# Gate tiles, decode rows and attention chunks mixed finely on TensorE in a two-layer decoder step

## The chip, the core and the metric

The kernel runs on one core of a Trainium2 chip. A core has a matrix engine (TensorE; PE in the profile, with its weight loads as PEld), a vector engine (VectorE, DVE), an activation engine (ScalarE, ACT), a general one (GpSimd, POOL), a queue engine that here only starts transfers (SyncE, SP), and 16 DMA engines. Engines run their own instruction streams and wait for one another by semaphores. The metric is the device time of one launch in microseconds (us). The profile also lists the clock that TensorE was granted: 1.00 is 2.4 GHz and 0.50 is 1.2 GHz.

## The reference, cut to what matters

One inference step of a two-layer decoder on 272 prompt rows (16 learned tokens and 256 new ones) and 8 decode rows, 280 in all, 1024 features wide. Layer 0 mixes by pooling and a state-space scan and ends in a dense feed-forward. The change lies in layer 1, gated linear attention (4 heads, keys of 128, values of 256), before its out projection and the mixture of experts:

```python
proj = xn @ w_in                                   # q, k (512 each), v, g (1024 each)
# prompt rows: chunks, state S (128 x 256 per head) carried from one to the next
att = einsum('bhtk,bhsk,bhtsk->bhts', qc, kc, decay)
o   = einsum(qc * exp(bc), S) + einsum(att, vc)
S   = exp(blast) * S + einsum(kc * exp(blast - bc), vc)
# each of the 8 decode rows has a state of its own
S = exp(gt)[..., None] * S + kt[..., :, None] * vt[..., None, :]
o = einsum('bhk,bhkv->bhv', qt, S)
# both
o = rmsnorm(o, gla_norm) * silu(g)
h = h + o @ w_out
```

## The kernel before, in words

Features lie on the 128 partitions and the 280 rows along the free axis. The order of the work on every engine is written out by hand; nothing plans it, and semaphores alone tie the engines together.

The projection `w_in` makes 24 tiles of 128 features (`project_qkvg`, L1600): tiles 0 to 3 are q, 4 to 7 k, 8 to 15 v, and 16 to 23 the gate g. A tile is 24 matmuls of 280 columns: 8 steps of the contraction, each in three parts (L1429 to L1431), since each fp32 operand is split into a rounded high part and a low part. The split weights wait in SBUF (`w_hi`, `w_lo`), and so do the split inputs (`x_hi` in the buffer `sq`, `x_lo` in `xn`). ScalarE evicts a gate tile through Silu (L738).

For each decode row b the kernel makes the outer products of its keys and values on TensorE ("outer", L1638: 4 matmuls of 8 rows and 256 columns, one per head; the value rows are masked to row b by `value_row`, L733), VectorE adds them to the decayed state (L1181), POOL saves the state, and TensorE reads the row's output from it ("row output", L1626: 8 matmuls of one column). States pass through three buffers (`samp`). An fp32 matmul has two records in the trace, so 8 and 16 records there; each of the 24 of a tile has one. Transposes (L1619, L1662, L1672) have one too.

The prompt attention has 4 chunks of 68 rows. For a chunk TensorE makes the output (L1686 from the scores and the values, L1688 from the state), the next chunk's scores (L1654), the transposes of its values (L1662) and keys (L1672), and the state's update (L1695). ScalarE evicts outputs (L767) and values (L760); VectorE masks scores (L1196), copies keys (L1202) and updates the state S (L1217).

The order on TensorE is tiles 0 to 16, the transposes of the decode rows' keys and values, then for b = 0 to 7 a whole tile 17 + b (while there is one), outer(b), row output (b - 1), and then all the attention. Squares and their sums (L776, L1719) and the out projection (L1459) follow.

```python
for b in range(NSAMP):
    if 17 + b < 24:
        project_qkvg(17 + b)
    ...            # outer products of row b, 4 matmuls
    if b:
        sample_output(b - 1)
sample_output(NSAMP - 1)
...
for c in range(NCH):
    chunk_output(c)
    if c + 1 < NCH:
        scores(c + 1)
        value_rows(c + 1)
    state_update(c)
    if c + 1 < NCH:
        key_rows(c + 1)
```

Of the kernel before, what the change touches and what calls it, by code (L numbers as in the profile page):

```python
# [13 lines left out]
P = 128  # L14
# [11 lines left out]
H = 4  # L26
# [49 lines left out]
GATED0 = 4  # L76

# [18 lines left out]
def build(nc, xT_d, vecs_d, cst_d, sel_d, s5p_d, h0_d, bcmp_d, ccmp_d, cblk_d, past_d, wpool_d, main_d,  # L96
# [3 lines left out]
    with ctx:  # L100
# [35 lines left out]
        def region(*shape, rows=P):  # L136
# [6 lines left out]
            if len(shape) == 3:  # L143
# [57 lines left out]
        vblk = work[0:NSAMP, at[0]:at[0] + 2 * H * DV].rearrange("p (n v) -> p n v", n=2)  # L201
# [11 lines left out]
        rms = gx  # L213
        assert at[0] <= W - TAIL - DC * NE, at[0]
# [72 lines left out]
        def unit_slot(n):  # L287
# [38 lines left out]
        vblk_ready, outer_done, samp_ready, so_done, so_copied = (  # L326
            sem(n) for n in ("vblk_ready", "outer_done", "samp_ready", "so_done", "so_copied"))
# [54 lines left out]
        def _(sp):  # L382
# [92 lines left out]
        def _(pool):  # L475
# [28 lines left out]
            def save_sample(b):  # L504
                pool.wait_ge(samp_ready, b + 1)
                pool.dma_start(glas_d[:, b], samp[:, b % NBUF]).then_inc(samp_saved[b % NBUF], 16)
# [18 lines left out]
        def _(act):  # L525
# [210 lines left out]
            for o in range(16, 24):  # L736
                act.wait_ge(dense_done, DB + o + 1)
                nc.scalar.activation(gS[:, o - 16, :], banks[(DB + o) % 2][:, 0:T], ACT.Silu).then_inc(q_copied, 1)  # L738
                if o == 16:
                    act.wait_ge(str_done, 3)  # L740
                    nc.scalar.copy(ktokS, pairs[0][0:NSAMP, 0, :]).then_inc(str_copied, 1)
                    nc.scalar.copy(vtokS[:, 0:512], pairs[0][0:NSAMP, 1, :]).then_inc(str_copied, 1)
                    nc.scalar.copy(vtokS[:, 512:1024], pairs[1][0:NSAMP, 0, :]).then_inc(str_copied, 1)
                    act.wait_ge(str_copied, 3)
                value_row(o - 16)
                if o in (16, 19, 21):
                    for n in ((0, 1, 2), (3, 4), (5, 6, 7))[(16, 19, 21).index(o)]:
# [3 lines left out]
            act.wait_ge(so_done, NSAMP)  # L751
            nc.scalar.copy(oT[:, :, NPROMPT:T],
                           pairs[2][:, 1, 0:DC * NSAMP].rearrange("p (b a) -> p a b", a=DC)).then_inc(so_copied, 1)

            def values_as_rows(c):
                act.wait_ge(vtr_done, c + 1)
                if c >= 2:
                    act.wait_ge(kv_done, 2 * (c - 1))
                for u in range(2):
                    last = nc.scalar.copy(vtok[c % 2][:, u * 512:(u + 1) * 512], pairs[0][0:CH, u, :])  # L760
                last.then_inc(vtr_copied, 1)

            values_as_rows(0)
            for c in range(NCH):
# [4 lines left out]
                last.then_inc(o_copied, 1)  # L769
                if c + 1 < NCH:  # L770
                    values_as_rows(c + 1)
            act.wait_ge(so_copied, 1)
# [105 lines left out]
        def _(dve):  # L878
# [294 lines left out]
            for b in range(NSAMP):  # L1173
                if b < NSUB + 3:
                    decayed(b)
                if b == 0:
                    dve.wait_ge(egs_ready, 1)
                dve.wait_ge(samp_loaded[b % NBUF], 16 * (b // NBUF + 1))
                dve.wait_ge(outer_done, b + 1)
                for h in range(H):  # L1180
                    last = v.scalar_tensor_tensor(samp[:, b % NBUF, h, :], samp[:, b % NBUF, h, :], egS[:, h, b:b + 1],  # L1181
                                                  pairs[b % 2][:, h // 2, (h % 2) * DV:(h % 2 + 1) * DV],
                                                  ALU.mult, ALU.add)
                last.then_inc(samp_ready, 1)
            dve.wait_ge(dec_exp, NSUB + 4)
# [231 lines left out]
        def _(pe):  # L1417
# [183 lines left out]
            def project_qkvg(o):  # L1601
                bank_free(DENSE_IN_O + o)
                pe.wait_ge(w_lo_ready, ROUNDS * BODY + o // 2 + 1)
                for k in range(DC):
                    if o == 0:
                        pe.wait_ge(x_lo_ready, DC + k + 1)
                    last = split_product(banks[(DENSE_IN_O + o) % 2][:, 0:T], o // 2, DC * (o % 2) + k,
                                         x_hi[:, k, :], x_lo[:, k, :], k == 0, k == DC - 1)
                last.then_inc(dense_done, 1)

            for o in range(17):
                project_qkvg(o)

            pe.wait_ge(q_copied, 16)
            for part in range(3):
# [4 lines left out]
                last.then_inc(str_done, 1)  # L1620

            def sample_output(b):

                pe.wait_ge(samp_ready, b + 1)
                for k in range(DC):
                    last = mm(pairs[2][:, 1, b * DC + k:b * DC + k + 1],  # L1626
                              samp[:, b % NBUF, k // VC, (k % VC) * P:(k % VC + 1) * P],
                              qT[:, k // VC, NPROMPT + b:NPROMPT + b + 1], start=True, stop=True)
                last.then_inc(so_done, 1)

            for b in range(NSAMP):
                if 17 + b < 24:
                    project_qkvg(17 + b)
# [386 lines left out]
```

## Time and profile before

| | |
|---|---|
| median of 3 runs | 997.28 us (996.67 to 1001.85) |
| the profiled execution | 995.13 us, of it 993.3 us from the first to the last instruction |
| TensorE busy | 889.0 us, 89% of the span |
| VectorE, ScalarE, GpSimd busy | 548.8, 441.2, 229.3 us |
| mean granted clock of TensorE | 0.890 |
| tiles 17 to 23 and the decode rows | 455.16 to 519.86 us |
| the prompt attention | 519.86 us to the first sum of squares at 581.88 us |

The span is what the engines' rows cover; the execution's own time is 1.8 us longer. A share of busy time says little by itself: an engine can be busy all the time and do its work at half its clock, and the profile has a row for the clock beside the busy shares.

### The profile page before, as it was taken

The page shows a single profiled execution, that of the slowest core. Times are in us where ns is not written, and L with a number is a line of the kernel's source. Part 1 is how long each engine was busy: PE and PEld are TensorE (multiplying, and loading weights), DVE is VectorE, ACT ScalarE, POOL GpSimd, SP SyncE. Part 2 cuts the span into 40 slices and gives each one's busy share as a digit, 9 for nine tenths or more (in the row PEclk, how much of TensorE's full clock was granted, in tenths as well). Part 3 has the DMA queues.
Part 4 walks back from the last instruction along what each step waited for, and adds up shares of the span by engine and source line. Part 5 has one row for each costly group of instructions (what it writes and reads, how often), then busy time and mean ns, then how long its engine had stood idle before and what let it go on. Part 6 is the DMA issues. An engine that isn't in the chain of part 4 may idle for free.

```text
span 993.3 us, 12516 instructions
## 1 busy us (share of the span) xinstructions
PE 889.0 (89%) x5107; PEld 798.7 (80%) x5107; DVE 548.8 (55%) x735; ACT 441.2 (44%) x626; POOL 229.3 (23%) x77
## 2 busy tenths in 40 slices
PE   5799977999986995999999989679999999999984
PEld 3688757999986993899988868676888888888863
DVE  6998134319733005772321251447869869869853
ACT  4818333324331333647511121225757657656742
POOL 4000052758754756385100000000000000000000
PEclk9977997999997997999875569759999999999987
DMA  9219151444343443353530002807779779769501
GB/s 344 86 43 61 43 211 52 167 170 172 133 178 112 167 171 135 104 210 124 171 106 1 1 21 75 329 2 251 272 259 354 291 270 366 276 250 376 187 1 46
DMA packets 39751, 163.56 MB, mean 165 GB/s; under 512 B 12616, under 2 KB 13912, under 8 KB 32144
## 3 DMA queue, kind: packets, MB, share of 16 engines
q1 hardware_dynamic: 30608, 151.65, 42.0%
q0 software_dynamic: 2528, 9.06, 2.7%
q10 hardware_dynamic: 6560, 2.08, 2.6%
q8 instruction: 38, 0.62, 0.3%
q14 instruction: 17, 0.14, 0.1%
HBM read 156.56 MB, written 6.22 MB: 164 GB/s over the span
## 4 chain that ended last, share of the span: by engine, by line
PE 69%; DVE 11%; issue 10%; POOL 5%; ACT 3%; DMA 1%; DVEq 0%; POOLq 0%; ACTq 0%
PE pair L1429 7%; PE pair L1431 7%; PE pair L1430 7%; PE pair L1787 6%; PE pair L1793 5%; PE pair L1788 5%; POOL w_lo L492 5%; PE pair L1459 4%; PE pair L1817 3%; PE pair L1821 3%; PE pair L1818 3%; PE pair L1767 2%; DVE xn L896 2%; PE pair L1626 2%; PE pair L1638 2%
## 5 line engine op out<-in xcount | busy, mean ns | idle before, releaser
L492 POOL TENSOR_TENSOR w_lo<-ring,w_hi 128x2048 fp32r<-128x2048 f32 x45 | 208.6, 4640 | 167.1 <-ACT w_hi L653 167.1
L1315 DVE TENSOR_TENSOR m_lo<-ring,m_hi 128x1792 fp32r<-128x1792 f32 (+1 forms) x120 | 193.5, 1649 | 47.3 <-ACT m_hi L803 46.7
L803 ACT CAST m_hi<-ring 128x1792 fp32r<-128x1792 f32 (+1 forms) x120 | 165.7, 1395 | 88.9 <-PE pair L1793 50.8
L1429 PE MATMUL pair<-x_hi,w_hi 128*128 128x280 f32 x544 | 163.6, 301 | 14.6 <-DVE x_lo L1114 13.4
L1431 PE MATMUL pair<-x_hi,w_lo 128*128 128x280 f32 x544 | 162.3, 298 | 0.0
L1430 PE MATMUL pair<-x_lo,w_hi 128*128 128x280 f32 x544 | 162.2, 298 | 0.0
L1429 PEld LDWEIGHTS pair<-x_hi,w_hi 128*128 128x128 f32 x544 | 106.5, 196 | 16.3 <-issue 15.4
L653 ACT CAST w_hi<-ring 128x2048 fp32r<-128x2048 f32 x45 | 85.6, 1904 | 66.8 <-PE pair L1431 66.8
L1430 PEld LDWEIGHTS pair<-x_lo,w_hi 128*128 128x128 f32 x544 | 106.2, 195 | 0.0
L1431 PEld LDWEIGHTS pair<-x_hi,w_lo 128*128 128x128 f32 x544 | 106.0, 195 | 0.0
L1787 PE MATMUL pair<-m_hi,xg_hi 128*128 128x448 f32 x256 | 95.5, 373 | 1.4 <-issue 1.4
L1788 PE MATMUL pair<-m_hi,xg_lo 128*128 128x448 f32 x256 | 94.7, 370 | 0.0
L903 DVE TENSOR_TENSOR xT<-xT,pair 128x280 f32<-128x280 f32 (+1 forms) x24 | 10.6, 440 | 119.9 <-PE pair L1431 67.3
L1459 PE MATMUL pair<-work,ring 128*128 128x280 f32 (+1 forms) x256 | 59.7, 394 | 4.5 <-DVE work L1235 3.9
L1793 PE MATMUL pair<-m_lo,xg_hi 128*128 128x448 f32 x256 | 63.5, 370 | 0.0
L1429 PE MATMUL pair<-h_hi,w_hi 128*128 128x280 f32 x176 | 52.4, 298 | 11.5 <-DVE h_lo L1127 11.5
L1459 PEld LDWEIGHTS pair<-work,ring 128*128 128x128 f32 x256 | 48.3, 190 | 15.9 <-DVE work L1235 3.3
L1787 PEld LDWEIGHTS pair<-m_hi,xg_hi 128*128 128x128 f32 x256 | 48.6, 190 | 8.4 <-issue 4.1
L1788 PEld LDWEIGHTS pair<-m_hi,xg_lo 128*128 128x128 f32 x256 | 48.7, 190 | 4.4
L1793 PEld LDWEIGHTS pair<-m_lo,xg_hi 128*128 128x128 f32 x256 | 48.6, 190 | 4.4
L1431 PE MATMUL pair<-h_hi,w_lo 128*128 128x280 f32 x176 | 52.1, 296 | 0.0
L1430 PE MATMUL pair<-h_lo,w_hi 128*128 128x280 f32 x176 | 52.1, 296 | 0.0
(315 smaller groups left out, 1497.3 us busy)
## 6 DMA issues: line engine op xcount, KB each, us to landing
ring<-in_main SPq DMA_DIRECT2D x58, 1024.0 KB, 4.8
ring<-in_up SPq DMA_DIRECT2D x64, 896.0 KB, 6.2
ring<-in_down SPq DMA_DIRECT2D x56, 512.0 KB, 5.6
work<-in_sgla POOLq DMA_DIRECT2D x8, 512.0 KB, 4.8
out_glas<-work POOLq DMA_DIRECT2D x8, 512.0 KB, 2.9
xT<-in_xT SPq DMA_DIRECT2D x1, 1120.0 KB, 5.5
out_yT<-xn ACTq DMA_DIRECT2D x8, 132.0 KB, 2.1
work<-in_cblk SPq DMA_DIRECT2D x1, 512.0 KB, 11.5
```

What stands on the lines that cost most here:

```text
L492: nc.gpsimd.tensor_tensor(w_lo[i % 3][:, :, :], ring[:, i % RAW, :].rearrange("p (t m) -> p t m", m=P), w_hi[i % 3][:, :, :].bitcast(F32), ...
L653: nc.scalar.copy(w_hi[i % 3][:, :, :], ring[:, i % RAW, :].rearrange("p (t m) -> p t m", m=P)).then_inc(w_hi_ready, 1)
L803: nc.scalar.copy(m_hi[n % NHI][:, 0:size], ringf[:, at_:at_ + size]).then_inc(hi_ready, 1)
L1315: v.tensor_tensor(m_lo[:, at_:at_ + size], ringf[:, at_:at_ + size], m_hi[n % NHI][:, 0:size].bitcast(F32), ALU.subtract).then_inc(lo_read ...
L1429: mm(out, wh, hi, start=start, stop=False)
L1430: mm(out, wh, lo, start=False, stop=False)
L1431: return mm(out, wl, hi, start=False, stop=stop)
L1459: last = mm(banks[d % 2][:, c0:T], slot(n)[:, (tile + k) % UT, :], rhs[:, k, c0:], start=(k == 0), stop=(k == kc - 1))
L1787: mm(pairs[x][:, u, 0:HW], xg_hi[:, k, c], w, start=(k == 0), stop=False)
L1788: mm(pairs[x][:, u, 0:HW], xg_lo[:, k, c], w, start=False, stop=False)
L1793: last = mm(pairs[x][:, u, 0:HW], xg_hi[:, k, c], m_lo[:, first:first + HW], start=False, stop=(k == DC - 1))
L1817: mm(pairs[2][:, u, :], hG_hi[:, f, :], w, start=(f == 0), stop=False)
```

## The change

The same matmuls, copies and vector operations are done in another order, and some buffers move.

- Gate tiles 16 to 20 are issued in four parts of 6 matmuls. Between the parts of tile 17 + b (b = 0 to 3) stand halves of outer(b) and of row output (b - 1).
- Only decode rows 0 to 3 (`EARLY`) come ahead of the attention. Rows 4 to 7 come one per chunk, outer products in two halves around the value transposes and the state update, the row's output at the chunk's end.
- Gate tiles 21 to 23 (after `G_LATE` = 20) come one each in chunks 0 to 2, a part behind every second output block.
- The mask for row b is now put on the keys (`key_row`, 512 columns) and no longer on the values (1024 columns). VectorE takes a row's state in two halves. ScalarE copies the decode rows' keys and values ahead of gate tile 16, and evicts the late gate tiles and the transposed values half by half between the chunks.
- Since the split inputs in `sq` and `xn` are now needed during the attention, the transposed values move to slot 3 of the weight ring, the attention's output to `vT`, and the gated output to `xn`; the masked keys lie in `gx`. Outputs of decode rows and scores share a bank (`SO` = 272). SP has one wait more ahead of the first expert weights that use slot 3.

```diff
+EARLY, G_LATE, SO = 4, 20, 272
...
-        oT = xn
-        vtok = [sq[0:CH, 0:4, :].rearrange("p a b -> p (a b)")[:, 0:H * DV],
-                sq[0:CH, 4:8, :].rearrange("p a b -> p (a b)")[:, 0:H * DV]]
-        oG = vT
+        oT = vT
+        vtok = [ring[0:CH, 3, n * H * DV:(n + 1) * H * DV] for n in range(2)]
+        oG = xn
...
                         wait_split(s)
+                        if s == 3:
+                            sp.wait_ge(kv_done, 2 * NCH)
...
-            def value_row(b):
+            def key_row(b):
 
                 if b >= 2:
-                    act.wait_ge(outer_done, b - 1)
-                nc.scalar.activation(vblk[:, b % 2], vtokS, ACT.Copy,
-                                     scale=cst[0:NSAMP, C_ID + b:C_ID + b + 1]).then_inc(vblk_ready, 1)
+                    act.wait_ge(outer_done, 2 * (b - 1))
+                nc.scalar.activation(kblk[:, b % 2], ktokS, ACT.Copy,
+                                     scale=cst[0:NSAMP, C_ID + b:C_ID + b + 1]).then_inc(kblk_ready, 1)
...
+            def sample(b, u):
+                if u == 0:
+                    dve.wait_ge(samp_loaded[b % NBUF], 16 * (b // NBUF + 1))
+                dve.wait_ge(outer_done, 2 * b + u + 1)
+                kv = pairs[b % 2][:, u, :] if b < EARLY else pairs[0][:, 1, :]
...
                 for h in range(H):
+                    if h % 2 == 0:
+                        sample(EARLY + c, h // 2)
                     dve.wait_ge(kv_done, 2 * c + h // 2 + 1)
...
+            def project_qkvg(o, part=None):
+                out = (banks[(DENSE_IN_O + o) % 2] if o <= G_LATE else pairs[0][:, 1, :])[:, 0:T]
...
+                for k in range(DC) if part is None else range(2 * part, 2 * part + 2):
...
+            for b in range(EARLY):
+                project_qkvg(17 + b, 0)
+                outer(b, 0)
+                project_qkvg(17 + b, 1)
+                outer(b, 1)
+                project_qkvg(17 + b, 2)
+                if b:
+                    sample_output(b - 1, 0)
+                project_qkvg(17 + b, 3)
+                if b:
+                    sample_output(b - 1, 1)
...
+                    if k % VC and G_LATE + 1 + c < 24:
+                        project_qkvg(G_LATE + 1 + c, h)
...
             for c in range(NCH):
+                b = EARLY + c
                 chunk_output(c)
                 if c + 1 < NCH:
                     scores(c + 1)
-                    value_rows(c + 1)
-                state_update(c)
+                outer(b, 0)
+                if c + 1 < NCH:
+                    value_rows(c + 1, 0)
+                state_update(c, 0)
+                outer(b, 1)
+                if c + 1 < NCH:
+                    value_rows(c + 1, 1)
+                state_update(c, 1)
                 if c + 1 < NCH:
                     key_rows(c + 1)
+                sample_output(b, 0)
+                sample_output(b, 1)
```

On TensorE, between a decode row and the next tile, the order before was a whole tile (its last rows here), the row's outer products, and the output of the row before:

```order
L1429 MATMUL pair<-x_hi,w_hi_58 128x280
L1430 MATMUL pair<-x_lo,w_hi_58 128x280
L1431 MATMUL pair<-x_hi,w_lo_61 128x280
L1638 MATMUL pair<-work 128x256 x4
L1626 MATMUL pair<-work 128x1 x8
```

Now (L1460 to L1462 are the tile's matmuls, L1688 the outer products, L1667 the row output) the same place reads as follows, from the second half of outer(1) on:

```order
L1688 MATMUL pair<-work 128x256 x2
L1460 MATMUL pair<-x_hi,w_hi_56 128x280
L1461 MATMUL pair<-x_lo,w_hi_56 128x280
L1462 MATMUL pair<-x_hi,w_lo_59 128x280
L1460 MATMUL pair<-x_hi,w_hi_56 128x280
L1461 MATMUL pair<-x_lo,w_hi_56 128x280
L1462 MATMUL pair<-x_hi,w_lo_59 128x280
L1667 MATMUL pair<-work 128x1 x4
```

Where 24 matmuls of a tile stood in a row, 6 stand now before another kind of matmul comes; only at the turn from tile 17 to tile 18, where there is no row output yet, are there 18.

On TensorE, from one chunk's output to the next one's (chunk 1 to chunk 2), the order before was scores, values' transposes, state update, keys' transposes:

```order
L1654 MATMUL pair<-work 17x17 x4
L1654 MATMUL pair<-work 34x17 x4
L1654 MATMUL pair<-work 51x17 x4
L1654 MATMUL pair<-work 68x17 x4
L1662 MATMUL pair<-cst,work 68x128 x8
L1695 MATMUL pair<-sq,work 128x256 x4
L1672 MATMUL pair<-cst,work 68x128 x4
```

Now (L1713 scores, L1688 outer products, L1723 and L1733 transposes, L1762 state update, L1667 row output, L1749 and L1751 the next chunk's output):

```order
L1713 MATMUL pair<-work 68x17 x4
L1688 MATMUL pair<-work 128x256 x2
L1723 MATMUL pair<-cst,work 68x128 x4
L1762 MATMUL pair<-ring,work 128x256 x2
L1688 MATMUL pair<-work 128x256 x2
L1723 MATMUL pair<-cst,work 68x128 x4
L1762 MATMUL pair<-ring,work 128x256 x2
L1733 MATMUL pair<-cst,work 68x128 x4
L1667 MATMUL pair<-work 128x1 x8
L1749 MATMUL pair<-work,ring 128x68
L1751 MATMUL pair<-work 128x68
```

Here a decode row's outer products and its output have come in; the tile's parts of this chunk all stand in its output block, two blocks apart.

## Rows read from the trace of the kernel before

**Rows 1.** Page, part 1 (busy us, share of the span, instructions); part 2's TensorE row.
```profile
PE 889.0 (89%) x5107; PEld 798.7 (80%) x5107; DVE 548.8 (55%) x735; ACT 441.2 (44%) x626; POOL 229.3 (23%) x77
...
PE   5799977999986995999999989679999999999984
```

**Rows 2.** Windows: stretch, its us, each engine's busy us (instructions), PEclk, DMA share, GB/s.
```profile
455.16:519.86 64.70, 64.05 (x363) 58.10 (x361) 22.53 (x40) 29.39 (x35) 14.20 (x15) 0.81 0.37 127
519.86:581.88 62.02, 59.76 (x322) 52.38 (x322) 11.88 (x37) 7.98 (x20) 0.00 (x0) 0.50 0.00 1
540.00:545.00 5.00, 5.00 (x26) 5.00 (x25) 0.00 (x0) 0.00 (x0) 0.00 (x0) 0.50 0.01 3
595.00:600.00 5.00, 5.00 (x23) 4.28 (x23) 0.82 (x2) 0.42 (x1) 0.00 (x0) 1.00 0.00 0
```

**Rows 3.** Windows within the decode rows.
```profile
466.00:468.00 2.00, 2.00 (x10) 1.48 (x10) 0.04 (x1) 2.00 (x3) 1.00 (x1) 1.00 0.00 0
476.00:477.00 1.00, 1.00 (x10) 1.00 (x10) 0.99 (x3) 1.00 (x2) 0.10 (x1) 1.00 0.71 111
478.00:480.00 2.00, 2.00 (x11) 2.00 (x10) 0.00 (x0) 0.89 (x1) 0.00 (x0) 0.50 0.92 281
482.00:484.00 2.00, 2.00 (x14) 1.54 (x12) 0.58 (x2) 0.82 (x1) 0.00 (x0) 1.00 0.03 12
485.00:488.00 3.00, 3.00 (x14) 3.00 (x15) 1.27 (x2) 0.00 (x0) 1.06 (x2) 0.50 0.47 178
512.00:516.00 4.00, 4.00 (x18) 3.32 (x17) 2.17 (x5) 0.00 (x0) 0.53 (x1) 0.51 0.33 131
```

**Rows 4.** Timeline, TensorE: start, us, line, shapes, records; a decode row at clock 1.00.
```profile
467.79 1.95 PE L1626 MATMUL pair<-work 128*128 128x1 f32 x16
469.60 0.37 PE L1429 MATMUL pair<-x_hi,w_hi 128*128 128x280 f32 x1
469.81 0.28 PE L1430 MATMUL pair<-x_lo,w_hi 128*128 128x280 f32 x1
...
472.50 0.29 PE L1430 MATMUL pair<-x_lo,w_hi 128*128 128x280 f32 x1
472.63 0.29 PE L1431 MATMUL pair<-x_hi,w_lo 128*128 128x280 f32 x1
472.85 1.99 PE L1638 MATMUL pair<-work 8*128 8x256 f32 x8
```

**Rows 5.** Timeline, TensorE: outer(0), and a tile from clock 0.50 to 1.00.
```profile
459.15 2.09 PE L1638 MATMUL pair<-work 8*128 8x256 f32 x8 [0.65 <-ACT work L733]
461.17 0.60 PE L1429 MATMUL pair<-x_hi,w_hi 128*128 128x280 f32 x1
461.57 0.43 PE L1430 MATMUL pair<-x_lo,w_hi 128*128 128x280 f32 x1
...
463.91 0.43 PE L1431 MATMUL pair<-x_hi,w_lo 128*128 128x280 f32 x1
464.14 0.38 PE L1429 MATMUL pair<-x_hi,w_hi 128*128 128x280 f32 x1
464.36 0.29 PE L1430 MATMUL pair<-x_lo,w_hi 128*128 128x280 f32 x1
```

**Rows 6.** Chain that ended last: start, us, what; TensorE's pieces at either clock.
```profile
474.84 1.88 PE pair L1626 x16
513.09 6.92 PE pair L1626 x32
522.61 2.66 PE pair L1654 x32
549.97 3.43 PE pair L1695 x8
```

**Rows 7.** Lines of ScalarE and VectorE in 519.86 to 581.88.
```profile
L760 ACT COPY sq<-pair 68x512 f32<-68x512 f32 x8 | 4.3, 582 | 13.6 <-PE pair L1662 13.6
L1217 DVE SCALAR_TENSOR_TENSOR work<-work,pair 128x256 f32<-128x256 f32 x12 | 5.2, 478 | 16.4 <-PE pair L1695 16.4
```

More of the change, by code:

```diff
@@ L213, in build @@
         rms = gx
+        kblk = gx.rearrange("p a b -> p (a b)")[0:NSAMP, 0:2 * H * P].rearrange("p (n d) -> p n d", n=2)
         assert at[0] <= W - TAIL - DC * NE, at[0]
@@ L1600, in _ @@
                    ).then_inc(gk_done, 1)
[L1601 to L1604, printed above, removed]
+            def project_qkvg(o, part=None):
+                out = (banks[(DENSE_IN_O + o) % 2] if o <= G_LATE else pairs[0][:, 1, :])[:, 0:T]
+                if not part and o <= G_LATE:
+                    bank_free(DENSE_IN_O + o)
+                    pe.wait_ge(w_lo_ready, ROUNDS * BODY + o // 2 + 1)
+                elif not part:
+                    pe.wait_ge(samp_ready, 2 * (EARLY - 1 + o - G_LATE - 1) if o > G_LATE + 1 else 2 * (EARLY - 1))
+                    pe.wait_ge(w_lo_ready, ROUNDS * BODY + o // 2 + 1)
+                for k in range(DC) if part is None else range(2 * part, 2 * part + 2):
                     if o == 0:
                         pe.wait_ge(x_lo_ready, DC + k + 1)
-                    last = split_product(banks[(DENSE_IN_O + o) % 2][:, 0:T], o // 2, DC * (o % 2) + k,
+                    last = split_product(out, o // 2, DC * (o % 2) + k,
                                          x_hi[:, k, :], x_lo[:, k, :], k == 0, k == DC - 1)
-                last.then_inc(dense_done, 1)
-            for o in range(17):
+                if part is None or part == 3:
+                    last.then_inc(dense_done, 1)
+            for o in range(16):
                 project_qkvg(o)
+            project_qkvg(16, 0)
+            project_qkvg(16, 1)
             pe.wait_ge(q_copied, 16)
@@ L1620, in _, with sample_output @@
                 last.then_inc(str_done, 1)
[L1622 to L1626, printed above, removed]
+            project_qkvg(16, 2)
+            project_qkvg(16, 3)
+            def sample_output(b, u):
+                if u == 0:
+                    pe.wait_ge(samp_ready, 2 * b + 2)
+                for k in range(4 * u, 4 * u + 4):
+                    last = mm(pairs[2][:, 1, SO + b * DC + k:SO + b * DC + k + 1],
@@ L1627, in sample_output @@
                               samp[:, b % NBUF, k // VC, (k % VC) * P:(k % VC + 1) * P],
                               qT[:, k // VC, NPROMPT + b:NPROMPT + b + 1], start=True, stop=True)
[L1629 to L1633, printed above, removed]
[L1634 to L1640 removed]
+                if u:
+                    last.then_inc(so_done, 1)
@@ new lines, in outer @@
+            def outer(b, u):
+                pe.wait_ge(kblk_ready, b + 1)
+                if b < EARLY:
+                    if b >= 2:
+                        pe.wait_ge(samp_ready, 2 * (b - 1))
+                    out = pairs[b % 2][:, u, :]
+                else:
+                    out = pairs[0][:, 1, :]
+                    if u == 0 and b - EARLY + G_LATE + 1 < 24:
+                        pe.wait_ge(q_copied, b - EARLY + G_LATE + 2)
+                    else:
+                        pe.wait_ge(samp_ready, 2 * b + u)
+                for i in range(2):
+                    h = 2 * u + i
+                    last = mm(out[:, i * DV:(i + 1) * DV], kblk[:, b % 2, h * P:(h + 1) * P],
+                              vtokS[:, h * DV:(h + 1) * DV], start=True, stop=True)
+                last.then_inc(outer_done, 1)
@@ L1656, in scores, with value_rows @@
                     last.then_inc(att_done, 1)
-            def value_rows(c):
-                if c:
-                    pe.wait_ge(vtr_copied, c)
-                for k in range(DC):
-                    last = nc.tensor.transpose(pairs[0][0:CH, k // 4, (k % 4) * P:(k % 4 + 1) * P],
-                                               vT[:, k, c * CH:(c + 1) * CH], ident)
+            def value_rows(c, u):
+                if c + u:
+                    pe.wait_ge(vtr_copied, 2 * c + u)
+                else:
+                    pe.wait_ge(samp_ready, 2 * (EARLY - 1))
+                for k in range(4):
+                    last = nc.tensor.transpose(pairs[0][0:CH, 0, k * P:(k + 1) * P],
+                                               vT[:, 4 * u + k, c * CH:(c + 1) * CH], ident)
                 last.then_inc(vtr_done, 1)
@@ L1682, in chunk_output @@
                     pe.wait_ge(S_ready, H * c)
+                else:
+                    pe.wait_ge(samp_ready, 2 * EARLY)
                 for k in range(DC):
@@ L1689, in chunk_output, with state_update @@
                                   start=False, stop=True)
-                last.then_inc(o_done, 1)
-            def state_update(c):
-                pe.wait_ge(ktr_copied, c + 1)
-                for h in range(H):
+                    if k == DC - 1:
+                        last.then_inc(o_done, 1)
+                    if k % VC and G_LATE + 1 + c < 24:
+                        project_qkvg(G_LATE + 1 + c, h)
+            def state_update(c, u):
+                if u == 0:
+                    pe.wait_ge(ktr_copied, c + 1)
+                for h in (2 * u, 2 * u + 1):
                     last = mm(banks[h // 2][:, (h % 2) * DV:(h % 2 + 1) * DV], ketok[:, h * P:(h + 1) * P],
```

94 lines of the change are left out of this document (52 added, 42 removed).

## The prediction

> **What bounds the kernel now.** I read the page's busy times first [rows 1]: TensorE works for 89% of the span, the next engine for 55%, and in the six slices (447 to 596 us) where the changed part lies TensorE shows 9 tenths and once 8. So the question there is not who waits, but at which clock TensorE works, and that is in windows. They cut the part in two [rows 2]: 455.16 to 519.86 us (tiles 17 to 23 and the eight decode rows) with a mean clock of 0.81, and 519.86 to 581.88 us (the attention) at 0.50 throughout. In the second, TensorE is busy for 59.76 of 62.02 us; ScalarE has 7.98 and VectorE 11.88 us of work. The two windows of 5 us inside it show 5.00 busy of 5.00 at 0.50, while the out projection, also 5.00 of 5.00, has 1.00 at 595. Both parts are bound by TensorE, and much of them by its lower level, 1.2 GHz.
>
> What the level costs is read from like pieces. The 24 matmuls of a tile follow each other every 0.13 us at 1.00 (472.50 to 472.63) [rows 4] and every 0.235 us at 0.50 (461.57 to 463.91 are ten steps) [rows 5]. A row output of 16 records takes 1.88 us at 1.00 and 6.92 / 2 = 3.46 us at 0.50 [rows 6]. Eight records with 256 columns take 1.92 us at 1.00 (outer products, 472.85 with its tail taken off) [rows 4]; the trace has none of these wholly at 0.50, and I take the state update, 8 records of 256 columns too, 3.43 us [rows 6]. So everything here takes about 1.8 times as long at the lower level.
>
> What TensorE did before the clock moved is in the windows of the decode rows [rows 3]. It was 1.00 at 466 to 468 and still at 476 to 477, two rows long, with whole tiles between outer products and row outputs; it was 0.50 at 478 to 480, back at 482, 0.50 again at 485 to 488 and from 512 on, where two rows stand without a whole tile between them. The return that can be seen instruction by instruction, at 464.14, came 13 matmuls into an unbroken tile that had begun at the lower level [rows 5]. In all of 519.86 to 581.88 us, where there is no tile, the clock did not come back once [rows 2].
>
> **The change part by part.** No arithmetic goes or comes except the mask, which ScalarE now puts on 512 columns and no longer on 1024. Everything else is a move, so the sum is made of three things: which level each piece gets, how often TensorE turns from one kind of matmul to another, and what waits.
>
> *Turns.* From the last tile matmul to the outer products is 0.22 us where 0.13 is usual, and from the first tile matmul behind a row output to the second 0.21 [rows 4]: 0.09 and 0.08 us at 1.00. At 0.50 the second is 461.17 to 461.57, 0.40 for 0.235 [rows 5]; with 0.10 for the other, a pair costs 0.17 us at the upper level and 0.27 at the lower. A decode row had one pair and has four. Tile 16 adds one. Each late tile has four pairs.
>
> *Decode rows 0 to 3 at the upper level.* A row with its tile, outer products and row output is 24 x 0.13 + 1.92 + 1.88 + 4 x 0.17 = 7.6 us; row 0 has no row output and two pairs, 5.4 us. From 455.3 (tile 17 at 455.16 and one pair for tile 16) row 1 starts at 460.7, row 2 at 468.3, row 3 at 475.9, and TensorE would be through at 483.5. At the lower level a row is 24 x 0.235 + 3.43 + 3.46 + 4 x 0.27 = 13.6 us, 6.0 more.
>
> *Where the clock falls.* The mixture per row is that of before, only finer, and in before it was held for two rows at the longest [rows 3]. I take the same here: rows 1 and 2 at 1.00, a fall at about 476, row 3 at 0.50. That ends the decode rows at 483.5 + 6.0 = 489.5.
>
> *From there on, all at 0.50.* The clock came back behind 13 tile matmuls in an unbroken run [rows 5]; after row 0 the changed order has no run of more than 6, and in each chunk the tile's parts stand between output matmuls, which before never had 1.00. So I take the lower level to the end of the stage. The attention itself is 62.0 us [rows 2]. To it come three tiles (3 x 5.64 = 16.9), four outer products (4 x 3.43 = 13.7), five row outputs (rows 3 to 7, 5 x 3.46 = 17.3) and 12 pairs of turns (3.2): 51.1 us. Off goes what the added matmuls fill of TensorE's idle 62.02 - 59.76 = 2.26 us; I take 2. The stage ends at 489.5 + 62.0 + 51.1 - 2 = 600.6 us, against 581.88: 18.7 later. The bounds for the fall: at the latest in the stretch without tiles that comes with keys, values, row 3's output and the first scores (none lost in row 3, and part of that stretch still at 1.00, about 4 us): 8.7 later than before. At the earliest in row 0, as in before at 461, with rows 1 to 3 at 13.6: 18.7 + 12 = 31 later, and up to 33 with part of row 0.
>
> *ScalarE and VectorE.* Per chunk ScalarE gets a gate tile's eviction and a mask more, under 2 us by its eviction of 512 columns in 0.58, and VectorE four state updates of 0.48 each [rows 7], against a chunk of some 29 us on TensorE. What they had per chunk was 7.98 / 4 and 11.88 / 4 us of 62.02 / 4 = 15.5 [rows 2]. The second half of the outer products waits for VectorE's first half, since both go through one bank, but four transposes and half an update, 1.3 us even at 1.00 (an estimate: half of 3.43 at 1.88 / 3.46, and as much again halved for the transposes), stand in between, and half a row's state is 0.96 us. I cost these at nothing; if the cover fails, four waits of under 1 us, 4 us in all. The last row's output now stands behind the last state update; it is in the five counted. SP's new wait is for the last state update, ahead of the first weights into slot 3, but those queue behind weights that wait for the out projection anyhow; nothing. POOL's saves and loads keep their distance of three buffers and get more time each.
>
> The sum: 995.13 us for the profiled execution, 18.7 more, with nothing changed after the stage: 1013.8, about 1014 us. The profiled execution was 2.15 us below the median of 997.28; against the median it is 1.7% slower.
>
> **The rivals.**
>
> *The clock holds (faster).* If the finer mixture keeps 1.00 from 464 to the end of the stage, the attention takes 62.0 x 1.88 / 3.46 = 33.7, three tiles 9.4, four outer products 7.7, five outputs 9.4, turns 2.0: from 483.5 that is 62.2, an end at 545.7 and 959 us. If it holds or returns in two chunks out of four, each saves some 13 us of the forecast, and with row 3 it comes to 1014 - 26 - 6 = 982. It decides as soon as one chunk with a tile runs at 1.00. For it: no wait and no long run of one-column matmuls in the decode rows, and stretches at 1.00 with the same content in before [rows 3]. Against it: at a chunk's turn there are row output, keys' transposes and output matmuls without a tile, and the attention gave 0.50 over all its 62 us with such matmuls [rows 2]. The Trainium skill ("TensorE: Matmul & The Clock Gate", "Why this matters for your kernels") says that a TensorE kept continuously busy comes to its full clock and stays there; by that rule this rival would be the likeliest, at 959. The trace disagrees: 5.00 us busy of 5.00 at 0.50 [rows 2], so the measurement decides. The same page ("LDWEIGHTS (loading the stationary operand)") gives weight loads a rate at 1.2 GHz whatever the array does; by it, matmuls of one column would gain nothing from the clock and this rival would be worth only its tiles. They go from 3.46 to 1.88 us [rows 6], so the price above stands. Chance 13%.
>
> *A late fall, and a return within chunk 0 (same).* Fall at the latest bound (8.7 later), and the tile in chunk 0, whose parts have only half as many output matmuls between them as in chunks 1 and 2, brings the clock back for the rest of that chunk, 5 us: 999. For it: the four parts of tile 21 lie within some 10 us. Against: no run over 6. Chance 13%.
>
> *The early fall (slower still).* In before the clock had fallen by 461.17, behind a wait of 0.65 us for ScalarE and outer(0) [rows 5]. Now ScalarE's copies come ahead of gate tile 16 and the wait should go; if it stays, the fall comes there and nothing brings the clock back: 1026 to 1028. Chance 17%; the forecast with a fall in rows 1 to 3 or just behind has 57%.
>
> **How the numbers follow.** The forecast's own range is 1004 (latest fall) to 1026. Between runs of one kernel 0.5% (5 us) is about what can be told from no change. The range reaches down to 994, short of the chunks at 1.00, and up to 1028: 86% by these cases, less for what I have not thought of. Faster by over 0.5%: 13%. Within: 13%. Slower: 57 + 17 = 74%.
>
> **What would show it right or wrong.** Right: a clock row at 1.00 for the first rows, at 0.50 from somewhere between 461 and 490 until the first sums of squares, tile matmuls at 0.235 us in the chunks, a chunk with a tile of 28 to 30 us, and a stage end near 600. Wrong: tile matmuls at 0.13 us in chunks 1 or 2; a chunk under 20 us; or TensorE idle behind VectorE or ScalarE for over 1 us per chunk.

## The result, and the profile after

The changed kernel takes 1023.71 us (median of 4 runs, 1023.09 to 1025.26) against 996.97 us for the kernel before: 1.0244 times as long, 95% interval 1.0195 to 1.0294. It is slower, by 26.7 us. The profiled execution took 1023.09 us, 27.96 more than that of before.

The page's busy times, to be held against [rows 1]:

```profile
PE 917.5 (90%) x5107; PEld 819.6 (80%) x5107; DVE 547.3 (54%) x735; ACT 438.5 (43%) x626; POOL 229.3 (22%) x77
```

TensorE's records are as many as before, and it is busy for 28.5 us more; VectorE and ScalarE are busy for 1.5 and 2.7 us less. The windows of the changed part (columns: stretch, its length, busy time and instructions of PE, PEld, DVE, ACT and POOL, TensorE's granted clock, DMA share, GB/s) answer to [rows 2, 3]:

```profile
455.00:461.00 6.00, 5.04 (x29) 3.87 (x28) 0.00 (x0) 5.88 (x9) 3.31 (x1) 1.00 0.52 175
461.00:465.00 4.00, 4.00 (x19) 3.73 (x18) 2.60 (x5) 3.96 (x7) 0.00 (x0) 0.57 0.35 145
465.00:468.00 3.00, 3.00 (x15) 2.06 (x14) 2.14 (x6) 2.28 (x2) 1.25 (x1) 1.00 0.00 0
468.00:519.00 51.00, 50.17 (x223) 45.28 (x223) 10.50 (x20) 14.10 (x19) 6.99 (x8) 0.50 0.21 73
519.00:523.00 4.00, 4.00 (x45) 3.23 (x45) 1.27 (x6) 0.57 (x2) 0.00 (x0) 0.93 0.00 0
523.00:615.00 92.00, 90.90 (x375) 76.65 (x374) 21.01 (x51) 12.59 (x28) 3.72 (x7) 0.50 0.11 41
```

TensorE hardly waits here, and nearly all of it runs at 1.2 GHz: 50.17 of 51 us and 90.90 of 92 us busy at 0.50. Before had 0.81 up to 519.86 us. Instruction by instruction (columns of the timeline: start, length, engine, line, operation, shapes, and in brackets the idle time ahead and what ended it):

```profile
457.60 1.13 PE L1688 MATMUL pair<-work 8*128 8x256 f32 x4 [0.96 <-ACT work L737]
461.18 0.32 PE L1460 MATMUL pair<-x_hi,w_hi 128*128 128x280 f32 x1
461.53 0.44 PE L1462 MATMUL pair<-x_hi,w_lo 128*128 128x280 f32 x1
...
468.14 0.42 PE L1462 MATMUL pair<-x_hi,w_lo 128*128 128x280 f32 x1
...
469.06 1.70 PE L1667 MATMUL pair<-work 128*128 128x1 f32 x8
...
475.41 2.07 PE L1688 MATMUL pair<-work 8*128 8x256 f32 x4
482.67 1.70 PE L1667 MATMUL pair<-work 128*128 128x1 f32 x8
489.02 1.22 PE L1688 MATMUL pair<-work 8*128 8x256 f32 x2
...
533.05 0.67 PE L1749 MATMUL pair<-work,ring 68*128 68x68 f32 x2
561.82 0.67 PE L1749 MATMUL pair<-work,ring 68*128 68x68 f32 x2
...
609.96 1.30 PE L1797 MATMUL pair<-sq,cst 128*128 128x280 f32 x2 [1.10 <-ACT sq L798]
```

The first outer product still waits for ScalarE's masked keys, 0.96 us where before waited 0.65 [rows 5]. The clock falls at 461.3 (tile matmuls from 0.13 us apart to 0.23), comes back at about 464.7 behind 18 tile matmuls in a row (the last two parts of tile 17 and the first of tile 18, since row 0 has no row output), and falls again at 468.1, ahead of the first row output (469.06). From there a row takes 489.02 - 475.41 = 13.6 us and chunk 1, from its first output matmul to that of chunk 2, 28.8 us. Only some 3.4 us from 519.3, behind the four parts of tile 21, are at 1.00 again. The stage ends with the first sum of squares at 609.96, 28.1 us after the 581.88 of before; that is all of the difference.

### The profile page after: what moved, and what is told of

The parts are those of the page before. It is cut to its first block, busy times and chain, and to the rows that moved or that the text cites. A ratio compares the mean times of both kernels' runs of the same rounds, so it can differ in the third digit from the quotient of the medians.

```text
span 1021.3 us, 12526 instructions
## 1 busy us (share of the span) xinstructions
PE 917.5 (90%) x5107; PEld 819.6 (80%) x5107; DVE 547.3 (54%) x735; ACT 438.5 (43%) x626; POOL 229.3 (22%) x77
## 4 chain that ended last, share of the span: by engine, by line
PE 70%; issue 10%; DVE 8%; ACT 5%; POOL 5%; DMA 1%; DVEq 0%; POOLq 0%; ACTq 0%
PE pair L1460 8%; PE pair L1461 7%; PE pair L1462 7%; PE pair L1865 5%; PE pair L1866 5%; PE pair L1871 5%; POOL w_lo L496 5%; PE pair L1490 5%; PE pair L1895 3%; PE pair L1688 3%; PE pair L1899 3%; PE pair L1896 3%; PE pair L1667 2%; PE pair L1845 2%; DVE xn L918 2%
## 5 line engine op out<-in xcount | busy, mean ns | idle before, releaser
L1460 PE MATMUL pair<-x_hi,w_hi 128*128 128x280 f32 x544 | 170.3, 313 | 14.6 <-DVE x_lo L1136 13.4
L1462 PE MATMUL pair<-x_hi,w_lo 128*128 128x280 f32 x544 | 166.2, 306 | 0.0
L1461 PE MATMUL pair<-x_lo,w_hi 128*128 128x280 f32 x544 | 166.2, 306 | 0.0
L1460 PEld LDWEIGHTS pair<-x_hi,w_hi 128*128 128x128 f32 x544 | 109.8, 202 | 19.8 <-issue 18.9
L1461 PEld LDWEIGHTS pair<-x_lo,w_hi 128*128 128x128 f32 x544 | 110.1, 202 | 0.0
L1462 PEld LDWEIGHTS pair<-x_hi,w_lo 128*128 128x128 f32 x544 | 109.8, 202 | 0.0
L1490 PE MATMUL pair<-xn,ring 128*128 128x280 f32 (+1 forms) x256 | 64.8, 414 | 9.4 <-DVE xn L1266 4.1
L1490 PEld LDWEIGHTS pair<-xn,ring 128*128 128x128 f32 x256 | 50.7, 201 | 22.8 <-issue 5.8
L1460 PE MATMUL pair<-h_hi,w_hi 128*128 128x280 f32 x176 | 52.3, 297 | 11.5 <-DVE h_lo L1149 11.5
L1462 PE MATMUL pair<-h_hi,w_lo 128*128 128x280 f32 x176 | 52.1, 296 | 0.0
```

Source lines behind the costliest of these rows:

```text
L1460: mm(out, wh, hi, start=start, stop=False)
L1461: mm(out, wh, lo, start=False, stop=False)
L1462: return mm(out, wl, hi, start=False, stop=stop)
L1490: last = mm(banks[d % 2][:, c0:T], slot(n)[:, (tile + k) % UT, :], rhs[:, k, c0:], start=(k == 0), stop=(k == kc - 1))
```

## The experiments

My theory is that the clock level which TensorE is granted decides the time, and that matmuls which stream few columns or use few rows of the array let it fall, or keep it down, although TensorE is busy; of the two, only the columns were varied. The rivals are the added turns between kinds of matmul; the placement as such, rows and tiles inside the chunks with their waits; and, for the place of the first fall, the mixture against the wait for ScalarE. Each time stands beside runs of the kernel before on the same chip.

**Parts or placement.** The first kernel keeps the changed placement and has whole tiles; the second keeps the placement of before and has tiles 17 to 23 in parts.

```diff
-                project_qkvg(17 + b, 0)
-                outer(b, 0)
-                project_qkvg(17 + b, 1)
+                project_qkvg(17 + b)
+                outer(b, 0)
                 outer(b, 1)
-                project_qkvg(17 + b, 2)
...
-                    if k % VC and G_LATE + 1 + c < 24:
-                        project_qkvg(G_LATE + 1 + c, h)
+                if G_LATE + 1 + c < 24:
+                    project_qkvg(G_LATE + 1 + c)
```

> The changed kernel with its placement kept (four rows and three tiles over the chunks), but every tile whole again: ahead of its row's outer products in rows 0 to 3, behind the eight output matmuls in a chunk. Theory (which clock level TensorE is granted decides, and runs of 24 tile matmuls bring the upper level back): tile matmuls at 0.13 us in most rows and in some chunks, the stage ends near 570, about 983 us. Rival turns: only the 21 pairs of turns that the parts added go, 0.17 to 0.27 us each, 4 to 6 us: 1018 to 1020. Rival placement (rows in the chunks wait for VectorE and ScalarE through one bank): no change, 1022 to 1026.

```diff
             for b in range(NSAMP):
-                if 17 + b < 24:
-                    project_qkvg(17 + b)
+                tile_part(b, 0)
...
                 for h in range(H):
                     last = mm(pairs[b % 2][:, h // 2, ...
+                    if h == 1:
+                        tile_part(b, 1)
```

> The kernel before, with all eight rows ahead of the attention, but tiles 17 to 23 in four parts between the halves of the outer products and of the row outputs. Theory: without a run of 24 tile matmuls the upper level is lost early and does not return, the eight rows take 13.6 us each, about 1025 us (1018 to 1032). Rival turns: 7 tiles with 3 more pairs, 0.17 to 0.27 us each, 3.6 to 5.7 us more: 1001 to 1003. Rival placement: as before, 996 to 998.

Whole tiles: 999.46 us (10 runs), ratio to before 1.0014 (0.999 to 1.0037), some 24 us below the changed kernel. Parts alone: 1030.04 us, ratio 1.0324 (1.0295 to 1.0353). So the parts cost time, and neither the turns (4 to 6 us) nor the placement explains it: with whole tiles the placement is as fast as before. The first windows are of whole tiles, the second of parts alone:

```profile
455.00:470.00 15.00, 15.00 (x106) 13.46 (x104) 5.41 (x11) 14.80 (x20) 5.89 (x2) 1.00 0.40 141
470.00:519.86 49.86, 48.57 (x262) 43.60 (x261) 14.15 (x31) 15.55 (x22) 8.04 (x10) 0.60 0.25 86
519.86:588.00 68.14, 67.19 (x340) 59.79 (x340) 13.66 (x36) 6.66 (x16) 2.66 (x5) 0.60 0.12 46
```

```profile
473.00:618.00 145.00, 142.84 (x630) 122.97 (x628) 30.57 (x70) 25.68 (x41) 10.34 (x14) 0.51 0.14 48
```

With whole tiles the clock averages 0.60 where the changed kernel had 0.50, but I had expected 983: more of the chunks was to come back. Neither run is pure. Whole tiles also hide the wait at the first outer product, worth some 11 us by the third group below; parts alone lengthen it to 2.98 us, since a quarter of a tile no longer covers ScalarE's copies. Purer is to hold whole tiles against the parts without that wait (third group): 1.0014 (0.999 to 1.0037) and 1.0185 (1.017 to 1.02) of before, each beside runs of before on its own chip. So the parts cost some 17 us of the change's 27, and the wait the rest.

**Columns.** Here order, count and waits stay. A row output's matmul reads its query column 128 times and writes 128 columns, of which the first is the result.

```diff
-                    last = mm(pairs[2][:, 1, SO + b * DC + k:SO + b * DC + k + 1],
+                    last = mm(pairs[2][:, 1, SO + b * DC + k:SO + b * DC + k + 128],
                               samp[:, b % NBUF, k // VC, (k % VC) * P:(k % VC + 1) * P],
-                              qT[:, k // VC, NPROMPT + b:NPROMPT + b + 1], start=True, stop=True)
+                              bc(qT[:, k // VC, NPROMPT + b:NPROMPT + b + 1], [P, 128]), start=True, stop=True)
```

> The changed kernel with one edit: each matmul of a row output reads its query column 128 times (moving operand of 128 columns, all the same column) and writes 128 columns, of which the first is used and the others are overwritten or left. Count, order and waits are unchanged. Theory: a one-column record takes 0.11 us at 1.00 and 0.21 at 0.50, and I expect the same of 128 columns; but with columns streaming through the array the upper level is held or comes back: the stage ends near 551 (545 to 565), about 965 us. Rivals turns and placement: nothing changes, 1022 to 1026. If a matmul of 128 columns is dearer (up to 0.05 us more per record, 128 records): 1030.

The same edit in the kernel before, where the outputs begin at column 0:

```diff
-                    last = mm(pairs[2][:, 1, b * DC + k:b * DC + k + 1],
+                    last = mm(pairs[2][:, 1, b * DC + k:b * DC + k + 128],
```

> The kernel before with the same one edit, row outputs with 128 moving columns instead of one. Theory: the decode rows stay at the upper level, and the attention begins there: 970 to 985 us, 978 likeliest. Rivals turns and placement: no change, 996 to 998; dearer matmuls: up to 1003.

The changed kernel with wide row outputs: 975.32 us, ratio to before 0.9785 (0.9759 to 0.9811), 48 us below the changed kernel, though 10 above the 965 that I had forecast. Before with them: 983.89 us, 0.9863 (0.9837 to 0.9889). A row output and five windows of the first, then two of the second:

```profile
477.13 1.05 PE L1667 MATMUL pair<-work 128*128 128x128 f32 x8
...
467.00:470.00 3.00, 3.00 (x15) 2.71 (x14) 0.87 (x2) 0.00 (x0) 3.00 (x1) 0.61 0.00 0
470.00:473.00 3.00, 3.00 (x23) 3.00 (x21) 0.00 (x0) 1.36 (x2) 1.85 (x3) 0.82 0.39 154
464.00:500.00 36.00, 35.17 (x274) 31.25 (x273) 13.52 (x29) 17.31 (x23) 8.25 (x8) 0.95 0.30 103
508.00:536.00 28.00, 28.00 (x247) 25.59 (x246) 6.71 (x20) 4.42 (x10) 1.06 (x2) 0.99 0.18 57
536.00:558.00 22.00, 21.02 (x98) 16.70 (x96) 7.41 (x17) 2.26 (x8) 1.59 (x3) 0.69 0.18 73
```

```profile
464.00:517.00 53.00, 52.17 (x380) 47.13 (x378) 22.67 (x45) 23.20 (x28) 11.47 (x14) 0.98 0.38 130
517.00:570.00 53.00, 51.93 (x266) 45.37 (x265) 10.30 (x31) 6.34 (x16) 0.00 (x0) 0.50 0.00 1
```

Eight records with 128 columns take 1.05 us at 1.00; one-column records take 1.88 us for 16 [rows 6], so hardly less. What the columns bring is the level: 0.95 and 0.99 where the changed kernel had 0.50, with its parts, turns and placement in place. This falsifies turns and placement as the cause. It also shows where the columns act: the falls at 461 and just before 468 are there with wide row outputs too, the second ahead of any row output, but the clock is back at 471, where with one column it stayed at 0.50 until 519. Stretches at 0.50 are left from 501 to 508, 536 to 542 and 550 to 556. In the kernel before the rows are held at 0.98, but the attention, which has no row output, stays at 0.50. With wide row outputs the changed order is even the faster one, by 0.9% (975.32 against 983.89 us): from the end of chunk 0 to the outputs of chunk 2, with tiles and row outputs in between, it has 0.99 where the attention of before stays at 0.50.

**The wait at the first outer product.** ScalarE's exponential for the decode decays, with its table load, goes ahead of tile 15's eviction, so that the copies of keys and values come earlier. TensorE's order is untouched.

```diff
             for o in range(16):
+                if o == 15:
+                    act.wait_ge(dec_arg, 1)
+                    nc.scalar.activation(egS, gx[:, :, NPROMPT:T], ACT.Exp).then_inc(egs_ready, 1)
                 act.wait_ge(dense_done, DB + o + 1)
...
-            act.wait_ge(dec_arg, 1)
-            nc.scalar.activation(egS, gx[:, :, NPROMPT:T], ACT.Exp).then_inc(egs_ready, 1)
```

> The changed kernel with ScalarE's exponential for the decode decays (and its table load) moved ahead of tile 15's eviction, so that its copies of the decode keys and values come about 1.5 us earlier. TensorE's order is unchanged; the wait of 0.96 us at the first outer product should go. Theory A (that wait brought the first fall at 461.3): the upper level lasts through rows 1 and 2, to about 476, two rows at 6.0 us each are saved: about 1011. Theory B (the mixture of parts, outer products of 8 rows and one-column matmuls brings the fall with or without a wait): a fall still before 470, at most the wait and a stretch of some us are saved: 1018 to 1023.

It took 1015.79 us (1012.55 to 1023.5), ratio 1.0193 (1.0111 to 1.0276). With so wide an interval I ran it a second time, beside the unedited changed kernel:

> The changed kernel a second time, beside the next one on the same chip, to see what of its first fall repeats. Theory A (the wait of 0.96 us brings the first fall): a fall near 461 again and 1022 to 1026. Theory B (the mixture does it, and small shifts in time decide where): the fall can also lie at 468 to 476, and runs spread over 1010 to 1026.

> The changed kernel without the wait at the first outer product, a second time. Theory A: a fall near 476 to 478 again, two rows more at the upper level, 8 to 12 us below the changed kernel of the same call: 1012 to 1016. Theory B: the same spread as the changed kernel, less at most 1 to 2 us for the wait.

The changed kernel: 1024.79 us, ratio 1.029 (1.0273 to 1.0306). Without the wait: 1013.84 us, 1.0185 (1.017 to 1.02). The intervals are apart, and the wait of 0.96 us costs 11 us. First the changed kernel, then without the wait:

```profile
458.28 1.12 PE L1688 MATMUL pair<-work 8*128 8x256 f32 x4 [0.96 <-ACT work L737]
...
461.00:464.00 3.00, 3.00 (x15) 2.67 (x15) 0.92 (x1) 2.97 (x5) 0.00 (x0) 0.67 0.69 289
464.00:470.00 6.00, 6.00 (x30) 4.79 (x28) 4.58 (x11) 3.96 (x4) 2.56 (x1) 0.78 0.00 0
470.00:518.00 48.00, 47.17 (x209) 42.28 (x209) 9.74 (x18) 13.43 (x17) 5.69 (x8) 0.50 0.23 77
```

```profile
455.00:473.00 18.00, 17.86 (x109) 14.50 (x108) 6.81 (x15) 16.12 (x20) 8.50 (x4) 1.00 0.33 121
482.00:506.00 24.00, 23.17 (x121) 21.73 (x121) 5.00 (x10) 2.17 (x4) 1.06 (x2) 0.50 0.13 44
512.00:599.00 87.00, 86.28 (x366) 73.51 (x364) 17.10 (x44) 8.20 (x19) 3.72 (x7) 0.50 0.12 43
```

Without the wait 1.00 lasts to about 475 us (478 in the first run of it), two rows longer; then everything is as in the changed kernel. Theory A holds, with a reserve: of four profiles with this wait and the changed order (the two above, wide row outputs, and wide chunk outputs below) three fell before 464, and one kept 1.00 to 472. The wait makes the early fall likely, not certain. All 14 profiles of this document say the same: of the nine in which TensorE waits 0.65 us or more for ScalarE ahead of the first outer product, eight show a fall between 460 and 464 us; of the five in which it doesn't, none shows one before 470.

**Columns of the chunk outputs.** Their 68 columns are read twice, 136 in all; the second copy falls where the next output goes, or nowhere.

```diff
-                    out = pairs[1][:, k // 4, (k % 4) * CH:(k % 4 + 1) * CH]
-                    last = mm(out, vtok[c % 2][:, k * P:(k + 1) * P], attS[:, c % 2, h, :], start=True, stop=(c == 0))
+                    out = pairs[1][:, k // 4, (k % 4) * CH:(k % 4 + 2) * CH].rearrange("p (n s) -> p n s", n=2)
+                    last = mm(out, vtok[c % 2][:, k * P:(k + 1) * P],
+                              bc(attS[:, c % 2, h, :].unsqueeze(1), [CH, 2, CH]), start=True, stop=(c == 0))
...
-                        last = mm(out, S[:, h, (k % VC) * P:(k % VC + 1) * P], qe[:, h, c * CH:(c + 1) * CH],
+                        last = mm(out, S[:, h, (k % VC) * P:(k % VC + 1) * P],
+                                  bc(qe[:, h, c * CH:(c + 1) * CH].unsqueeze(1), [P, 2, CH]),
```

Alone, in the changed kernel:

> The changed kernel with only the chunk outputs widened, from 68 to 136 moving columns (the same columns twice); row outputs keep one column. Theory (level): the decode rows stay as they were, but the chunks with a tile get the upper level for long stretches: 985 to 1005, about 995. Rival that only one-column matmuls matter: 1022 to 1027 (136 columns may take 0.014 us more a record at 0.50, 112 records).

It took 1010.05 us, ratio 1.0144 (1.0065 to 1.0223), where I had forecast 995. Its first window and those of chunks 0 and 1:

```profile
455.00:470.00 15.00, 14.04 (x89) 11.49 (x89) 4.34 (x9) 14.82 (x19) 5.01 (x2) 1.00 0.41 141
512.00:524.00 12.00, 12.00 (x85) 10.20 (x84) 2.25 (x8) 1.66 (x4) 0.00 (x0) 0.78 0.00 0
536.00:542.00 6.00, 6.00 (x67) 5.75 (x65) 0.00 (x0) 1.08 (x3) 0.00 (x0) 0.97 0.00 0
```

The outputs with a tile between them come back to 0.97, so one-column matmuls are not the only ones that count. This is also the profile in which the decode rows kept 1.00 until 472, ahead of any chunk output, but its trace tells the two apart. From the first outer product to the first chunk output it takes 49.7 us where the changed kernel took 52.7, and from there to the first sum of squares 84.5 where that took 99.7. So most of the gain is the chunks'. In the kernel before, with wide row outputs, the edit is cleaner:

> The kernel before with row outputs of 128 and chunk outputs of 136 moving columns. Theory (level): the attention, which with wide row outputs alone was at 0.50 from 517 on, keeps or regains 1.00 in a part of it: 965 to 980, about 972. Rival: the chunk outputs make no difference there, since transposes, scores and state updates stand between them: 983 to 986.

It took 971.23 us, ratio 0.9758 (0.9681 to 0.9835), against 983.89 and 0.9863 (0.9837 to 0.9889) without; its four runs spread from 968 to 978.

```profile
464.00:516.00 52.00, 51.17 (x374) 46.12 (x373) 20.93 (x41) 21.51 (x26) 11.46 (x14) 0.99 0.38 132
516.00:531.00 15.00, 14.92 (x80) 13.03 (x79) 2.82 (x9) 1.74 (x4) 0.00 (x0) 0.50 0.01 1
531.00:554.00 23.00, 20.83 (x187) 18.84 (x185) 7.74 (x23) 5.04 (x13) 0.00 (x0) 0.98 0.01 1
```

From chunk 1's outputs on the attention, at 0.50 without the edit, runs at 0.98; its last 23 us are the third window. The changed kernel with all of it (whole tiles, both kinds of output wide):

> The changed kernel with whole tiles, row outputs with 128 moving columns, and chunk outputs with 136 (the 68 columns of a chunk read twice, the second copy overwritten or unused). Placement as in the changed kernel. Theory (level): it stays at or returns to 1.00 in nearly all of the stage, an end near 547: about 962 (957 to 975), below both kernels and below the 975 of wide row outputs alone. Rival turns: 975 less 4 to 6: 970. Rival that only the row outputs mattered: 970 to 976.

It took 974.88 us (972.0 to 983.48), ratio 0.9797 (0.9715 to 0.9878). I had forecast 962; it is no better than wide row outputs alone, as the last rival said. Its stage ends at 559.6, not 547, with stretches at 0.50 in the chunks, at state updates and outer products. Why the wide chunk outputs help before's order and not this one is not settled.

**Work in a wait, and the fine mixture with wide matmuls.** In the profile of before with both edits the clock falls at 515.1, 1.2 us behind a wait of 0.83 us in which VectorE made the masks of chunk 0 (until 513.79):

```profile
513.89 2.86 PE L1686 MATMUL pair<-work,sq 68*128 68x136 f32 x16 [0.83 <-issue]
```

Eight transposes that nobody needs now stand in that wait:

```diff
             scores(0)
+            for k in range(DC):
+                nc.tensor.transpose(pairs[1][0:CH, k // 4, (k % 4) * P:(k % 4 + 1) * P], vT[:, k, 0:CH], ident)
             pe.wait_ge(q_copied, 24)
```

> The kernel before with wide row and chunk outputs (971 us in the last call), and eight transposes more: between the first scores and chunk 0, where TensorE waited 0.83 us for the masks, it transposes the values once more into a bank that chunk 0 overwrites. Nothing uses them. Theory (level): with the wait filled the upper level lasts into chunk 0 and does not fall at 516.5: 14 us at 0.50 become some 7.5, about 963 (958 to 968). Rival (work is time): 8 transposes of 0.11 to 0.21 us in an idle 0.83: 971 to 973.

It took 962.8 us (961.97 to 964.6), ratio 0.9672 (0.9657 to 0.9687). That is the best version here, 32 us below before and 62 below the changed kernel on the same chip.

```profile
466.00:549.00 83.00, 80.36 (x647) 72.49 (x645) 31.95 (x74) 28.81 (x44) 11.48 (x14) 1.00 0.24 83
```

The clock is at 1.00 from 466 to the stage's end at 549. The interval overlaps that of the kernel without the transposes at its edge, so the times alone don't settle the gain. The profiles show it: the stretch at 0.50 from 516 to 531 is gone, and from the first outer product to the first sum of squares it takes 87.7 us for 95.2. Last, the changed kernel as it is, parts and placement, without the wait and with both kinds of output wide (the edits above together):

> The changed kernel, its tiles still in four parts and its rows and tiles still over the chunks, without the wait at the first outer product and with row outputs of 128 and chunk outputs of 136 moving columns. Theory (level): the upper level lasts through rows 0 to 3 and comes back in the chunks, an end near 548 to 555: about 966 (960 to 973). Rival (fine mixing as such costs time by turns and waits): 975 or more, as with wide row outputs alone.

It took 972.16 us, ratio 0.9763 (0.9731 to 0.9795), six more than forecast, and its interval overlaps that of wide row outputs alone. The windows of rows 0 to 3 and of the end of chunk 0:

```profile
455.00:500.00 45.00, 44.04 (x341) 38.38 (x340) 16.61 (x35) 27.20 (x37) 12.86 (x9) 1.00 0.37 128
500.00:506.00 6.00, 6.00 (x21) 4.17 (x20) 2.59 (x8) 1.44 (x3) 1.07 (x2) 0.56 0.23 88
```

The same order that ran at 0.50 for most of the time from 461 on keeps 1.00 through all four rows. And the parts no longer cost anything that shows: whole tiles with the same wide outputs took 0.9797 of before, parts 0.9763, with intervals that overlap. What is left at 0.50 lies around outer products and state updates; whether their 8 and 68 rows are the reason was not tried.

## Why the prediction was right, and where it was not

**The mechanism.** It was right: slower because tiles in parts leave TensorE at its lower level, 1014 forecast and 1024 measured, inside the forecast's own range of 1004 to 1026. What the sum did not say is the condition: the parts cost this only beside matmuls of few columns, since with wide ones the same order takes 972 us.

**The terms at the lower level.** A decode row: 13.6 forecast, 13.6 measured. A chunk with a tile: 28 to 30, and 28.8. A tile matmul in the chunks: 0.235, and 0.23. After the stage nothing changed: it ends 28.1 later, and the execution was 27.96 longer.

**ScalarE and VectorE at nothing.** Right: TensorE is busy for 90.90 of the last 92 us, VectorE for 21.01 and ScalarE for 12.59. The bank that the two halves of a row's outer products share could have made TensorE wait, and it did not; the cover that I put at 1.3 us there comes to 1.4 by its own terms.

**A reading.** I spoke of two windows of 5 us inside the attention of before; [rows 2] has one of them, 540 to 545 us. The other says the same:

```profile
555.00:560.00 5.00, 5.00 (x25) 5.00 (x25) 0.00 (x0) 0.00 (x0) 0.00 (x0) 0.50 0.00 0
```

**The step that failed** is "ScalarE's copies come ahead of gate tile 16 and the wait should go". The copies did move, but TensorE reaches the first outer product earlier too (a quarter of tile 17 in, not a whole tile), and the copies stand behind a table load of 1.28 us and an exponential. So TensorE waited 0.96 us, longer than before, and the fall came at 461.3 and for good at 468.1, not at 476. This was the condition of my early-fall rival (17%, 1026 to 1028), and the result lies between it and the forecast. The runs without the wait show that the rest of the sum stood: a fall at 475 to 478 for 476, the first sum of squares at 602.8 and 599.4 for 600.6, and 1013.84 us against 995.14 of before beside it, 18.7 us later as forecast. That it meets the forecast to the tenth is luck: its five runs spread over 2 us, and a return to 1.00 from 509 to 512 is in it that the sum did not have. The lesson is that a wait is only gone when both sides of it have been moved on paper; I moved ScalarE's and left TensorE's where it had been.

**"After row 0 the changed order has no run of more than 6", and so no return.** Nearly right. Two short returns came. The one at 464.7, behind the 18 adjoining tile matmuls of row 0, is outside that sentence, but the early-fall rival had ruled it out. The other, at 519.3 in chunk 0, came where the rival of a late fall and a return within chunk 0 had put it; it lasted 3.4 us and decided nothing.

**The rivals.** "The clock holds" needed a chunk with a tile at 1.00, and none came. With wide matmuls the same order runs at 972 to 975 us, with stretches at 0.50 left, against the 959 worked out for 1.00 throughout. The Trainium skill ("TensorE: Matmul & The Clock Gate", "Loop structure matters more than you think") lays the loss of the clock on waits between matmuls; its example is a long wait for a DMA ahead of every matmul. The runs agree in kind on the first fall, though here a single wait of 0.96 us cost 11 us, and disagree on the rest: 90.90 of 92 us busy at 0.50. By that rule alone wide row outputs, which take no wait away, would have changed nothing; they took 48 us off.

## What to carry to other kernels

A TensorE that is busy at 0.50 is not at its limit: look at the clock column before counting matmuls, and at how many columns each matmul next to the fall streams; whether few rows matter too is not shown here. A matmul of one column took about as long as one of 128 (0.94 and 1.05 us for eight records), so widening it with columns that nobody reads was nearly free and can hold the upper level; splitting long dense runs to fill gaps between thin matmuls can lose it. A short wait beside thin matmuls can cost ten times its length (11 us for 0.96), so look for such waits first, and fill one with harmless matmuls if it can't be removed.

## What the runs showed that I had not expected

- A wait of 0.96 us cost 11 us, and taking it away moved no instruction of TensorE's.
- More work took less time: 64 row-output matmuls with 128 columns for one brought 48 us in the changed kernel and 13 in the one before (983.89 for 997.16). Eight useless transposes in a wait took 7.5 us off the stage (95.2 to 87.7).
- The order that lost by 2.4% with one-column row outputs wins by 0.9% when both orders have wide ones (975.32 against 983.89 us), and with wide chunk outputs too no difference is clear (972.16 without its wait, 971.23): which order is better hung on the shape of matmuls that neither order changes.
